# Seven block products in place of eight for pairs of gate tiles, with the latents moved behind them

**Profile.** How to read it: one execution, slowest core, us unless ns; L and a number is a source line. 1 busy time by engine, 2 the same in 40 slices (tenths; PEclk the granted TensorE clock), 3 DMA queues, 4 the chain that set the end, 5 groups by cost and what they waited for, 6 DMA issues and landing times.

```text
span 1861.5 us, 30229 instructions
## 1 busy us (share of the span) xinstructions
PE 1849.0 (99%) x11250; PEld 1734.6 (93%) x11250; DVE 1046.2 (56%) x1852; ACT 741.8 (40%) x1307; POOL 429.6 (23%) x341
## 2 busy tenths in 40 slices
PE   9999999999999999999999999999999999999998
PEld 8899999999988999999999999999999999998886
DVE  3126565556768512432466676666766679853642
ACT  4234324333422221221355565555555567651100
POOL 0013133223311010000042432434324344400000
PEclk9999999999999999999999999999999999999999
DMA  8120222222255312233302111111121185553521
GB/s 264 57 87 33 76 83 84 72 83 73 70 195 164 131 46 73 83 100 120 100 27 67 42 55 55 56 51 46 51 75 38 30 255 185 189 203 127 166 86 45
DMA packets 162059, 178.91 MB, mean 96 GB/s; under 512 B 23376, under 2 KB 137424, under 8 KB 161712
## 3 DMA queue, kind: packets, MB, share of 16 engines
q1 hardware_dynamic: 155632, 158.08, 26.8%
q10 hardware_dynamic: 6160, 19.14, 2.9%
q0 software_dynamic: 176, 0.43, 0.1%
HBM read 130.86 MB, written 46.76 MB: 95 GB/s over the span
## 4 chain that ended last, share of the span: by engine, by line
PE 94%; DVE 2%; ACT 2%; issue 1%; DMA 1%; POOL 0%; DVEq 0%; ACTq 0%; SPq 0%; POOLq 0%
PE ps L124 27%; PE ps L126 26%; PE ps L125 26%; PE ps L2126 3%; PE ps L2105 2%; PE ps L2104 2%; PE ps L550 1%; PE ps L510 1%; PE ps L576 1%; PE ps L559 1%; PE ps L579 1%; ACT h_p L2239 1%; PE ps L539 1%; PE ps L561 1%; PE ps L2682 1%
## 5 line engine op out<-in xcount | busy, mean ns | idle before, releaser
L2016 POOL TENSOR_SCALAR h_p<-h_p,h_rsum 128x128 f32<-128x128 f32 (+3 forms) x127 | 217.8, 1717 | 420.5 <-DVE h_rsum L2368 420.1
L124 PE MATMUL ps<-act_h,a_w_l 128*128 128x384 f32 x576 | 202.0, 351 | 0.0
L126 PE MATMUL ps<-act_h,a_w_h 128*128 128x384 f32 x576 | 192.9, 335 | 0.0
L125 PE MATMUL ps<-act_l,a_w_h 128*128 128x384 f32 x576 | 192.8, 335 | 0.0
L124 PE MATMUL ps<-act_h,m_c_l 128*128 128x384 f32 x480 | 160.9, 335 | 0.0
L126 PE MATMUL ps<-act_h,m_c_h 128*128 128x384 f32 x480 | 160.4, 334 | 0.0
L125 PE MATMUL ps<-act_l,m_c_h 128*128 128x384 f32 x480 | 160.4, 334 | 0.0
L118 DVE TENSOR_TENSOR h_pt_l<-ps,h_pt_h 128x128 fp32r<-128x128 f32 (+2 forms) x192 | 100.5, 552 | 60.2 <-ACT h_pt_h L113 59.8
L113 ACT ACTIVATE h_pt_h<-ps 128x128 fp32r<-128x128 f32 (+2 forms) x192 | 86.8, 489 | 88.3 <-PE ps L2126 88.1
L2239 ACT ACTIVATE h_p<-ps,h_mx 128x128 f32<-128x128 f32 (+7 forms) x128 | 94.8, 741 | 67.1 <-DVE h_mx L2364 66.7
L124 PE MATMUL ps<-o_w,o_g 128*128 128x512 f32 x288 | 112.3, 390 | 0.0
(11 more groups left out here) (326 smaller groups left out, 4955.0 us busy)
## 6 DMA issues: line engine op xcount, KB each, us to landing
a_w_raw<-in_w_in_a SPq DMA_DIRECT2D x24, 512.0 KB, 5.0
m_c_raw<-in_w_in_b SPq DMA_DIRECT2D x20, 512.0 KB, 4.2
scratch_gate<-m_sg SPq DMA_DIRECT2D x16, 576.0 KB, 5.2
o_w_raw<-in_w_out_b SPq DMA_DIRECT2D x16, 512.0 KB, 5.8
h_gate<-scratch_gate SPq DMA_DIRECT2D x60, 128.0 KB, 2.0
scratch_og<-h_gate SPq DMA_DIRECT2D x60, 128.0 KB, 1.7
s_ct_raw<-in_cache_ckv_turned SPq DMA_DIRECT2D x7, 1024.0 KB, 5.2
o_g_raw<-scratch_og SPq DMA_DIRECT2D x24, 256.0 KB, 4.5
```

The lines of the kernel that those rows point to most:

```text
L124: nc.tensor.matmul(out, ll, rh, start=first, stop=False)
L125: nc.tensor.matmul(out, lh, rl, start=False, stop=False)
L126: return nc.tensor.matmul(out, lh, rh, start=False, stop=last)
L2016: nc.gpsimd.tensor_scalar(x, x, rsum[:, u % PB], None, ALU.mult).then_inc(S["p_ready"], 1)
```

**Starting point.**

| | before |
|---|---|
| time, median of 3 runs | 1863.63 us (1863.49 to 1863.78) |
| profiled execution, its own time | 1863.33 us |
| its span in the trace | 1861.5 us, granted clock 0.998 |
| TensorE busy | 1849.0 us (99%) |
| VectorE busy | 1046.2 us (56%) |
| ScalarE busy | 741.8 us (40%) |
| GpSimd busy | 429.6 us (23%) |
| chain that ended last | PE 94%, DVE 2%, ACT 2%, issue 1%, DMA 1% |
| matmuls with the column weights (`m_c_h`, `m_c_l`) | 3 lines x 480, 334 to 335 ns each |

**Reference program.**

```python
def shared_latent_kv(x, pos, w_dkv, kv_norm_g):      # w_dkv: 1024 x 320
    kv = jnp.einsum('btd,de->bte', x, w_dkv)
    c = rms_norm(kv[..., :KV_LORA], kv_norm_g)
    kr = rope(kv[..., KV_LORA:], pos)
    return c, kr

def mla_queries(x, pos, w_in, q_norm_g, w_uq, w_uk): # w_in: 1024 x (512 + 2048)
    proj = jnp.einsum('btd,de->bte', x, w_in)
    cq = rms_norm(proj[..., :Q_LORA], q_norm_g)      # 4 tiles of 128 columns
    gate = proj[..., Q_LORA:]                        # 16 tiles, used as silu(gate)
    ...
```

**Modification.** The gates 0, 1, 14 and 15 and the query latents keep the old form. The gates 2 to 13 are taken in six pairs. For a pair of tiles and the first two groups of frames, the 2 x 2 x 2 block products (tile of the pair, group of frames, lower or upper half of the input rows) are replaced by seven, in the manner of Strassen and Winograd: sums of weight blocks (GpSimd, for each pair) are multiplied with sums of frame blocks (VectorE and GpSimd, once), and the results are added by VectorE. Every block product has 4 x 3 = 12 matmuls, so a pair takes 7 x 12 + 48 = 132 matmuls where it took 144. The four frame sums, each 128 x 1536, and the four weight sums of a pair, each 128 x 512, are split in high and low parts like the rest. The order of the stage becomes: gates 0 and 1, the six pairs, the four query latents, gates 14 and 15. The latent keys and the splits of the next stage's weights stand among the last of these.

```diff
+PAIRED = (HEADS - 4) // 2
...
+DIRECT = [NCQ, NCQ + 1] + list(range(NCQ)) + [NCQ + HEADS - 2, NCQ + HEADS - 1]
...
+DIRECT_BANK = [0, 3, 0, 3, 0, 3, 0, 0]
...
+SPLIT_ORDER = ([("column", 0), ("column", 1), ("frames", 1), ("frames", 0), ("pair", 0, 0), ("pair", 0, 1), ("sums", 0, 0), ("sums", 0, 1),
+                ("frames", 2), ("frames", 3), ("sums", 0, 2), ("sums", 0, 3)]
+               + [x for p in range(1, PAIRED) for x in [("pair", p, 0), ("pair", p, 1)] + [("sums", p, i) for i in range(4)]]
+               + [("column", n) for n in range(2, 8)])
+SPLIT = {x: i + 1 for i, x in enumerate(SPLIT_ORDER)}
...
+        def load_paired(p):
+            if p == 1:
+                sp.wait_ge(c_done, 2)
+            elif p >= 2:
+                sp.wait_ge(c_done, product_count(p - 2, PRODUCTS))
+            for f in range(2):
+                c = NCQ + 2 + 2 * p + f
+                sp.dma_start(c_raw[pair_set(p)][:, f], w_cols[:, :, c * P:(c + 1) * P]).then_inc(c_loaded[pair_set(p)], 16)
...
+        lower, upper = slice(0, nh), slice(nh, KD)
+        pool.wait_ge(y_done, NT)
+        pool.wait_ge(tl_done, 7)
...
+        nc.gpsimd.tensor_tensor(t_raw[2][:], h3, h1, ALU.subtract).then_inc(pooled, 1)
...
+        def weight_sums(p):
+            x = c_raw[pair_set(p)]
+            a, b = x[:, 0], x[:, 1]
+            pool.wait_ge(c_loaded[pair_set(p)], loads_of_pair(p))
+            if p >= 2:
+                pool.wait_ge(c_done, product_count(p - 2, PRODUCTS))
+            s = [sums_of(p, i)[2][:] for i in range(4)]
+            nc.gpsimd.tensor_tensor(s[0], b[:, lower], b[:, upper], ALU.add).then_inc(pooled, 1)
+            nc.gpsimd.tensor_tensor(s[2], a[:, lower], b[:, lower], ALU.subtract).then_inc(pooled, 1)
+            pool.wait_ge(pooled, POOLED["sums", p, 0])
+            nc.gpsimd.tensor_tensor(s[1], s[0], a[:, lower], ALU.subtract).then_inc(pooled, 1)
+            pool.wait_ge(pooled, POOLED["sums", p, 1])
+            nc.gpsimd.tensor_tensor(s[3], a[:, upper], s[1], ALU.subtract).then_inc(pooled, 1)
...
         pool.wait_ge(x_ready, 2 * NT)
+        weight_sums(0)
+        pool.wait_ge(pooled, POOLED["third", 1])
+        nc.gpsimd.tensor_tensor(t_raw[2][:], t_raw[2][:], t_part[2][:], ALU.add).then_inc(pooled, 1)
+        for p in range(PAIRED):
+            if p + 1 < PAIRED:
+                weight_sums(p + 1)
+            for n, src, f, tg in ((2, first_kept, 0, 0), (3, first_kept, 1, 1), (5, second_kept, 0, 1), (6, third_kept, 1, 0)):
+                pool.wait_ge(sig_done, sigmoid_count(p, n))
+                nc.gpsimd.tensor_tensor(gate_part(p, f, tg), gate_part(p, f, tg), src[:], ALU.mult).then_inc(pooled, 1)
+        pool.dma_start(cos[:].rearrange("p a b -> p (a b)"), d["cos_nat"]).then_inc(const_loaded, 16)
+        pool.dma_start(sin[:].rearrange("p a b -> p (a b)"), d["sin_nat"]).then_inc(const_loaded, 16)
...
+        def paired_tiles(p):
+            pe.wait_ge(low_done, SPLIT["pair", p, 1])
+            pair_free(pe, p)
+            if p == 0:
+                pe.wait_ge(gate_out, 1)
+            plain(p, 0, 0, 0, 0, True, True).then_inc(c_done, 1)
+            if p == 0:
+                pe.wait_ge(gate_out, 2)
+            plain(p, 3, 0, 0, 2, True, False)
+            plain(p, 3, 0, 1, 2, False, True).then_inc(c_done, 1)
+            pe.wait_ge(low_done, SPLIT["sums", p, 1])
+            pe.wait_ge(low_done, SPLIT["frames", 1])
+            summed(p, 1, 1, turned_frames(1)).then_inc(c_done, 1)
+            plain(p, 2, 0, 1, 0, True, True).then_inc(c_done, 1)
+            pe.wait_ge(copied, p + 1)
+            pe.wait_ge(low_done, SPLIT["sums", p, 2])
+            pe.wait_ge(low_done, SPLIT["frames", 2])
+            summed(p, 0, 2, turned_frames(2)).then_inc(c_done, 1)
+            pe.wait_ge(combined, combined_count(p, 1))
+            pe.wait_ge(low_done, SPLIT["sums", p, 0])
+            pe.wait_ge(low_done, SPLIT["frames", 0])
+            summed(p, 1, 0, turned_frames(0)).then_inc(c_done, 1)
+            pe.wait_ge(gate_out, gated_count(p, 1))
+            plain(p, 3, 1, 0, 2, True, False)
+            plain(p, 3, 1, 1, 2, False, True).then_inc(c_done, 1)
+            pe.wait_ge(combined, combined_count(p, 2))
+            pe.wait_ge(low_done, SPLIT["sums", p, 3])
+            summed(p, 2, 3, lambda kt: frames(nh + kt, 1)).then_inc(c_done, 1)
+            pe.wait_ge(combined, combined_count(p, 3))
+            pe.wait_ge(low_done, SPLIT["frames", 3])
+            s = pair_set(p)
+            for kt in range(nh):
+                mm = product(nc, paired_bank(p, 0), (c_h[s][:, 1, nh + kt], c_l[s][:, 1, nh + kt]), turned_frames(3)(kt), kt == 0, kt == nh - 1)
+            mm.then_inc(c_done, 1)
...
+        for p in range(PAIRED):
+            paired_tiles(p)
+        def first_of(n):
+            pe.wait_ge(low_done, SPLIT["column", n])
+            if n == 2:
+                pe.wait_ge(gate_out, gated_count(PAIRED - 2, 2))
+                pe.wait_ge(combined, combined_count(PAIRED - 2, 7))
...
+            columns(n, 0)
+        first_of(2)
+        columns(2, 1)
+        columns(2, 2)
+        first_of(3)
+        columns(3, 1)
+        columns(3, 2)
+        first_of(4)
+        latent(0)
+        columns(4, 1)
+        latent(1)
+        turn_latent(0)
+        columns(4, 2)
+        latent(2)
+        turn_latent(1)
+        first_of(5)
+        latent(3)
+        turn_latent(2)
+        columns(5, 1)
+        columns(5, 2)
+        latent(4)
+        turn_latent(3)
+        first_of(6)
+        pe.wait_ge(const_set, 3)
+        pe.wait_ge(copied, latent_count(NCQ - 1))
+        pe.wait_ge(pooled, POOLED["squares", NCQ - 1])
+        for t in range(NT):
+            mm = nc.tensor.matmul(bank[:, 3, t:t + 1], sums[:, t * P:(t + 1) * P], ones[:], start=True, stop=True)
+        mm.then_inc(ss_done, 1)
+        latent(5)
+        turn_latent(4)
+        columns(6, 1)
+        pe.wait_ge(rep_ready, 1)
+        spread_rows(range(4), 4)
+        spread_rows(range(4, 8), 5)
+        spread_rows(range(8, 9), 3)
+        latent(6)
+        turn_latent(5)
+        columns(6, 2)
+        latent(7)
+        turn_latent(6)
+        first_of(7)
+        latent(8)
+        turn_latent(7)
+        columns(7, 1)
+        turn_latent(8)
+        columns(7, 2)
...
+        high_frames(1)
+        high_frames(0)
+        high_pair(0, 0)
+        high_pair(0, 1)
+        gate_columns(0)
+        high_sums(0, 0)
+        high_sums(0, 1)
+        high_frames(2)
+        high_frames(3)
+        high_sums(0, 2)
+        high_sums(0, 3)
+        gate_columns(1)
+        for p in range(PAIRED):
+            paired_tiles(p)
+        high_columns(3)
+        high_columns(4)
+        latent_columns(2)
+        act.wait_ge(kv_loaded, 16)
...
+        def first_frames():
+            (h0, l0), (h1, l1) = parts(lower, early), parts(lower, middle_cols)
+            nc.vector.tensor_tensor(t_raw[0][:], h1, h0, ALU.subtract).then_inc(combined, 1)
+            nc.vector.tensor_tensor(t_part[0][:], l1, l0, ALU.subtract).then_inc(combined, 1)
+            dve.wait_ge(combined, 2)
+            nc.vector.tensor_tensor(t_raw[0][:], t_raw[0][:], t_part[0][:], ALU.add).then_inc(combined, 1)
+        def less_frames(i, rows, cols, other, count):
+            h, l = parts(rows, cols)
+            dve.wait_ge(combined, count)
+            nc.vector.tensor_tensor(t_raw[i][:], h, t_raw[other][:], ALU.subtract).then_inc(combined, 1)
+            dve.wait_ge(combined, count + 1)
+            return nc.vector.tensor_tensor(t_raw[i][:], t_raw[i][:], l, ALU.add)
+        def low_frames(i):
+            dve.wait_ge(high_done, SPLIT["frames", i])
+            round_low(nc, t_l[i][:], t_raw[i][:], t_h[i][:]).then_inc(low_done, 1)
...
+            gate_buffers_free(dve, p)
+            add(4, 2, gate_part(p, 0, 0), first_kept)
+            dve.wait_ge(combined, combined_count(p, 1))
+            if p:
+                dve.wait_ge(pooled, POOLED["gated", p - 1, 3])
+            add(5, 0, third_kept[:], second_kept)
+            if more:
+                low_pair(p + 1, 0)
+                low_pair(p + 1, 1)
+            add(6, 1, second_kept[:], second_kept)
+            dve.wait_ge(combined, combined_count(p, 3))
+            add(6, 1, gate_part(p, 1, 1), third_kept)
+            if more:
+                low_sums(p + 1, 0)
+                low_sums(p + 1, 1)
+            gated(4, 1, 2, 3)
+            if more:
+                low_sums(p + 1, 2)
+            dve.wait_ge(combined, combined_count(p, 4))
+            add(8, 2, gate_part(p, 0, 1), second_kept)
+            if more:
+                low_sums(p + 1, 3)
+            add(9, 0, gate_part(p, 1, 0), third_kept)
...
+        first_frames()
+        less_frames(1, upper, middle_cols, 0, 3).then_inc(combined, 1)
+        less_frames(3, upper, early, 1, 5).then_inc(combined, 1)
+        low_frames(1)
+        low_frames(0)
+        low_pair(0, 0)
+        low_pair(0, 1)
```

(280 more changed lines are left out.)

297 lines of the change are left out of this document (141 added, 156 removed).

**Predicted.** TensorE, busy 99% of the span, was taken to bound the stage: 1863.6 - 12.5 saved + 10.9 startup idle + 2.0 after the last pair + 3.5 for end and handovers = 1867.5 us, range 1861.5 to 1873.5.

**Outcome.** Run time went up by 1.0%.

| | before | after |
|---|---|---|
| time, median of four runs | 1863.56 us | 1882.96 us (1882.64 to 1883.20) |
| ratio of after to before | | 1.0105, interval 1.0092 to 1.0117 |
| span of the profiled execution | 1861.5 us | 1881.2 us |
| mean granted TensorE clock | 0.998 | 0.992 |
| TensorE busy | 1849.0 us | 1844.1 us |

What follows compares the result with a forecast made beforehand.

Steps and rivals of the forecast that it cites:

- The saving: In the six pairs: 72 matmuls dropped at 0.173 us each, so at most 12.5 us comes back.
- The place of the loss: Start of the pairs: TensorE idles 10.9 us, 5.4 before the first block product and 5.5 more before the second.
- the duration of VectorE's operations: Start: estimated 1.76 us for 1536 columns, 0.69 for 512; 27.3 us of work, second gating ending near 666.9 us.
- the 3.5 us put down for the end of the stage and for handovers: Two estimates without rows: about 2 us for the stage's dense end, about 1.5 us for engine handovers at the start.
- the slow clock: TensorE behind its waits: the forecast sum had no term for it.
- The rivals: Experiments' rival account of VectorE's slow operations: 1883 us with GpSimd's sums left out, 1888 with three operations moved; no chance given.
- After the last pair 2.0 us of wait: After the last pair: VectorE adds the last product and only then splits the next tile, costing 2.0 us.
- the latents, the two last gates and the next stage's start: Stage end: dense chain of latents, gating 14 and final gating ahead of the next stage's banks, about 2 us.
- The 1.5 us for handovers along the start: Long chain of the start: handovers between engines, about 1.5 us, an estimate without a row.

**Why the prediction was wrong.**

**The saving was right.** The forecast took 72 matmuls at 0.173 us as 12.5 us. Measured, a pair takes 22.88 us where two tiles took 24.96 us: 12.5 us.

**The place of the loss was right in the main, its size was not.** The forecast said that TensorE would stand still at the start of the pairs, because VectorE must first make and split the sums of the frames, and put that at 10.9 us. Measured were 21.9 us of waits there: 5.0 us ahead of the last layer-norm tile's transpose, 13.1 us ahead of the first block product and 3.8 us ahead of the second, where the forecast had nothing, 5.4 us and 5.5 us.

**The step that failed is the duration of VectorE's operations.** They were worked out from rows of the old kernel, in which GpSimd was nearly idle at the time: 1.76 us for 1536 columns, VectorE free at 639.6 us, and the second gating (VectorE's last operation on the second gate tile, which the second block product waits for) done at 666.9 us. Each number holds, to about 1 us, when GpSimd is quiet: with GpSimd's sums of the start and of the first two pairs left out the operations took 1.75 and 1.76 us, VectorE was free at 639.7 us, the second gating was done at 665.85 us, and the kernel took 1866.6 us, within 1 us of the 1867.5 us forecast. That this total came so near is in part luck, since two errors nearly cancel: the 3.5 us put down for the end of the stage and for handovers were hardly there (0.5 us), while the slow clock, which the sum left out, was: 1.6 us behind the second gating in the trace, and executions of this kernel that were not traced took up to 1.6 us longer than the traced one. In the change itself VectorE was free at 645.9 us, since two layer-norm operations that take 1.40 us took 7.80; the frame operations took up to 4.95 us; and the second gating was done at 681.66 us.

**The main cause of the 19.4 us that the change lost is therefore that the change puts GpSimd operations with two SBUF operands beside VectorE operations with two SBUF operands, on the one chain that TensorE waits for.** Leaving GpSimd's part at the start out took 16.3 us off the time (1882.96 to 1866.61 us). Leaving out only its three frame operations took off 10.0 us (1873.01 us), and moving these three to VectorE, so that the critical engine had 5.3 us more to do, still took off 4.4 us (1878.56 us). The rivals, that the operations are slow in themselves or through the loads of weights, predicted no change or a slower kernel. The other 3.1 us (1866.61 against 1863.56 us before) come without GpSimd's work at the start: the startup of VectorE, with the waits and the slow clock that it leaves, costs more than the six pairs bring.

How the two engines meet shows in the trace of the change:

```profile
637.13 3.86 POOL L1518 TENSOR_TENSOR m_t_part<-act_l 128x1536 f32<-128x1536 f32 x1
```

VectorE's second layer-norm operation was issued near 637.6 us, while this one ran, and ended at 641.5 us, 0.5 us after it; alone it takes 0.74 us. The first one did the same with the GpSimd operation before (633.53 us, 3.64 us long, ended at 637.17): it took 3.98 us and ended at 637.71, again 0.5 us after. Times like these are what comes out when one waits for the other's end, and not when the two share a rate. An operation of VectorE with one operand in PSUM took 1.34 us at 672.22 us, while GpSimd was busy with a weight sum, and 1.35 us at 680.31 us, with GpSimd idle. The Trainium skill names this pairing in "SBUF — State Buffer", section "Who interferes with whom": "A DVE instruction with two SBUF inputs contends with a GpSimd instruction that reads SBUF". The trace agrees, with 3.98 us against 0.74 us. The same section excepts an instruction with at most one SBUF input, outside the modes in which VectorE uses two ports. The trace agrees with that too, with the 1.34 us.

**The clock was left out of the sum.** Behind the waits TensorE's granted clock fell to 0.50 (1.2 GHz), with a matmul of 384 columns every 0.32 us instead of 0.173. Filling the waits with idle matmuls took 2.4 us off (1880.52 us). So the clock is a real but small part, and less than the 6.5 us of slow work in the trace: slow work that runs into a later wait is not lost again. Behind the last pair the fall did not come every time. In the trace of the change a wait of 1.8 us was followed by 11 slow matmuls (1.5 us); in the traces of the kernel without GpSimd's sums at the start and of the one with three operations moved to VectorE the same wait was followed by none. The Trainium skill, "TensorE: Matmul & The Clock Gate", section "What's actually happening", has the two levels and says that activity releases the throttle; the 0.50 behind the waits and 1.00 in the busy stretches agree.

**The rest.** After the last pair 2.0 us of wait were forecast and 1.8 were measured. For the latents, the two last gates and the next stage's start 2 us were forecast and 0.5 were measured, so the dense end of the stage holds up better than was feared. The 1.5 us for handovers along the start had no row behind them, and no run shows them: with GpSimd quiet the second gating ended 1.05 us earlier than the sum without them had it. The gain of the seven products is there when the startup is not: with VectorE's frame sums left out as well as GpSimd's work, the kernel took 1856.5 us, 7.0 us under before, with 2.9 us of waits, 1.5 us of slow clock behind the last pair and about 1 us without an account between it and the full 12.5 us.

The times and the traces fit: between the two profiled executions, of the change (1883.00 us) and of the kernel without GpSimd's work at the start (1865.56 us), lie 17.4 us, of which 15.8 are VectorE's chain and 1.5 the fall of the clock behind the last pair, which the second did not have.

What stays open: why the clock fell behind that wait in some executions only, and how fast a complete kernel with both kinds of sums kept apart in time would be. That was not tried.

**What to carry to other kernels.**

A duration read from the old trace is a duration in the old company. Before pricing new work on VectorE, list what GpSimd will do at the same time, and if both read two operands from SBUF, allow for each VectorE operation waiting until a whole GpSimd operation has ended; here 0.74 us became 3.98. Handing work to an idle GpSimd can be dearer than doing it on the busy engine: three operations moved from GpSimd to the critical VectorE made the kernel 4.4 us faster. And a saving in steady state (2.1 us for a pair) has to be repeated often enough to pay its setup: six pairs brought 12.5 us, and the frame sums alone, with GpSimd quiet at the start, cost 10.1 us (1866.61 against 1856.54).

**What was not expected of the hardware.**

- VectorE's scalar_tensor_tensor of 512 columns (two SBUF operands and one value for each partition) was held up just like tensor_tensor: 743 ns alone, 3982 ns beside GpSimd.
- GpSimd loses as well: 128 x 512 sums took 1.29 us alone and 2.81 us beside VectorE, the 128 x 1536 addition 5.01 us beside it.
- A wait of 1.8 us behind the last pair was followed by a fall of the clock in some traces and in others not. In the change TensorE resumed at 820.54 us with a matmul every 0.173 us, and from 821.9 to 825.1 us began one every 0.32 us (windows of TensorE, kernel after; below them, the same place without GpSimd's work at the start, where TensorE resumed at 804.77 us and the clock stayed at 1.00):

```profile
818.00:820.00 2.00, 0.76 (x5) 1.00 0.03 8
820.00:822.00 2.00, 1.46 (x8) 0.95 0.95 278
822.00:824.00 2.00, 2.00 (x8) 0.50 1.13 324
824.00:826.00 2.00, 2.00 (x10) 0.70 1.03 419
826.00:828.00 2.00, 2.00 (x14) 1.00 0.87 296
```

```profile
800.00:810.00 10.00, 8.22 (x48) 1.00 0.60 197
```
